# A decoder's second mixer: reading a sample's state with the state or with C as the stationary operand

## The chip, the cores and the metric

The kernel runs on one core of a Trainium2 chip. The metric is the device time of one execution in microseconds. The engines have one instruction queue each: TensorE (PE, its weight loads are PEld), VectorE (DVE), ScalarE (ACT), GpSimd (POOL) and SyncE (SP), which issues the transfers.

## The reference

The kernel does one inference step of a small decoder trunk for a prompt of 256 tokens and 8 sample tokens (T = 264): a first mixer (RWKV-7 and HGRN2), a channel mixer with 16384 single-neuron experts, a second mixer (Mamba-2), the channel mixer again, and a last norm. The change is in the second mixer's scan. For the samples, which are one token long, this is what it computes (32 heads of 64 values, 4 groups of 8 heads, state 128):

```python
s = s * jnp.exp(a_end)[..., None, None] + jnp.einsum('bsgn,bsgrp->bgrpn', bc, xc)
y = jnp.einsum('btgn,bgrpn->btgrp', cc, s)      # the reading, with the new state
```

The second line is the reading: for sample b and group g, the 512 values of the group (8 heads x 64) are products of the state, 128 x 512, with the group's column of C, 128 long. In f32 that is done in full precision.

## The kernel before

`ssm_scan` is one block in which all engines work through queues written out by hand. The states of the samples are in SBUF as `states`, [128 state, slot, 2048 values] with three slots; sample b uses slot b % 3. SyncE stores a state once it is updated, and loads that of sample b + 3 into the slot once reading b is done (`token_out`).

The prompt is done in 8 pieces, `work` = (half, group), and the 8 samples ride along, one for each piece. In iteration n TensorE's queue is:

- `log_rows(n + 1)`: 8 bf16 products that VectorE's `gaps(n + 1)` waits for
- `add(0, g)` and `grow(g)` for the first half of a group, or `carry(g)` for the second
- `spread(n + 1)`: 4 products (`outer_made`) that make the update of sample n + 1; VectorE's `update` adds each to the state (L2287), and the bank of every second one is then free for the next
- `outcome(n)`: 8 products, the prompt's result
- `outputs(n)`: the reading of sample n, after `updated` has come to 4 (n + 1)
- `add(1, g)` after the second half of a group

VectorE's queue in iteration n is `gaps(n + 1)`, then `end_state(g - 1)` and `begin_state(g)` for a first half, `update(n + 1)` and `finish(n)`. ScalarE takes an exponential of what `gaps` left, and GpSimd multiplies it with the mask (L2263). GpSimd scales each sample's state by its decay (L2260) ahead of the update.

The reading before (L2129) has C as the stationary operand. A column of C alone would give a row of 512 values on one partition, and rows of different samples would have to be on different ones. So C is laid into a mask: `c_mask[:, g, b, :]` is 32 columns, all zero but column 8 g + b. Four products of 512 columns for each sample, 32 in all, add up in one bank, `reading[0:32, 512]`, from the first sample to the last. The mask is cleared by GpSimd at the block's start (`c_cleared`) and filled by one strided copy of VectorE (L2320, `c_masked`), ahead of the two subtractions (L2324, L2326) that the first turning products of TensorE (L2103) wait for. At the end ScalarE copies the bank to SBUF (L2250, `read_copied`), TensorE turns the rows in four products (L2208, `read_turned`), and VectorE writes them to `y` in four copies (L2362). The block's end follows, and then `ssm_out`, the output projection.

The first mixer's samples are read in another form: `reads` in `hgrn_sample` (L1618) has the 128x128 state tile as the stationary operand and one column as the moving one.

The profile has two records of TensorE for each product in full-precision f32.

Of the kernel before, what the change touches and what calls it, by code (L numbers as in the profile page):

```python
# [13 lines left out]
P = 128  # L14
D_MODEL = 1024
SEQ = 256
DEC = 8
T = SEQ + DEC
KC = D_MODEL // P
RMS_EPS = 1e-6  # L20
SSM_SLOTS = 3


class Count:
# [6 lines left out]
    def inc(self, ins, by=1):  # L31

        ins.then_inc(self.sem, by)
        self.at += by
        return self.at
# [1721 lines left out]
GROUPS = 4  # L1757
INNER_TILES = 16
# [267 lines left out]
def ssm_scan(core, d, causal, c, xdt, s, states, y):  # L2026
# [10 lines left out]
    with ExitStack() as own:  # L2037
        x_tok = core.sb(own, "x_tok", [P, HALVES, INNER])
        x_stack = core.sb(own, "x_stack", [STACK, INNER], F32R)
        b_stack = core.sb(own, "b_stack", [STACK, 512])  # L2040
        b_masked = core.sb(own, "b_masked", [STACK, 2, 512], F32R)
        c_mask = core.sb(own, "c_mask", [P, GROUPS, DEC, GROUPS * DEC])
        sum_tok = core.sb(own, "sum_tok", [P, HALVES, HEADS])
        late = core.sb(own, "late", [P, HALVES, HEADS])
        last_end = core.sb(own, "last_end", [P, HEADS])
        grown = core.sb(own, "grown", [P, 2, 512])
        decay = core.sb(own, "decay", [P, 2, 8, P])
        state = core.sb(own, "state", [P, INNER])
        read_rows = b_stack[0:GROUPS * DEC, :]
        columns = Room(decay.rearrange("p a h t -> p (a h t)"))  # L2050
        stack_room = columns.take([P, INNER_TILES + GROUPS, STACK])
        columns_hi = stack_room.bitcast(F32R)
# [1 line left out]
        outer, row_banks, y_bank, wide, reading = banks[0:2], banks[2:4], banks[4], banks[5], banks[6]  # L2054
        small = banks[7]
        work = [(half, g) for g in range(GROUPS) for half in range(HALVES)]
        names = ("cb_made", "row_turned", "row_copied", "b_masked", "tok_turned", "tok_copied", "late_ready", "late_exp",
                 "late_made", "inside_made", "stack_cleared", "upper_made", "stack_made", "c_cleared", "c_masked", "read_copied", "read_turned", "outer_made", "updated", "decayed", "token_out", "rows_made", "gaps_made",
                 "gaps_exp", "weighted", "y_made", "y_copied", "state_added", "state_begun", "grow_made", "grow_exp",
                 "carry_made", "carry_used", "end_scaled", "state_ended")  # L2060
        counts = {name: Count(nc, name) for name in names}
        inc = lambda name, ins: counts[name].inc(ins)
        sem = lambda name: counts[name].sem
# [5 lines left out]
        with nc.Block() as block:  # L2069
# [16 lines left out]
            def _(pe):  # L2086
# [5 lines left out]
                for half in range(HALVES):  # L2092
                    for g in range(GROUPS):
                        last = pe.matmul(row_banks[half][:, g * P:(g + 1) * P], c[:, 16 + g, halves[half]],
                                         c[:, 20 + g, halves[half]], start=True, stop=True)
# [3 lines left out]
                for q in range(5):  # L2099
                    if q >= 2:  # L2100
                        pe.wait_ge(sem("row_copied"), q - 1)
                    for i in range(4):
                        last = pe.transpose(outer[q % 2][0:STACK, i * P:(i + 1) * P], stack_room[:, 4 * q + i, :],  # L2103
                                            core.ident)
                    inc("row_turned", last)
                for n, (dst, half, q, src, at) in enumerate(jobs):
                    if n >= 2:
                        pe.wait_ge(sem("tok_copied"), n - 1)
                    for i in range(4):
                        last = pe.transpose((y_bank, wide)[n % 2][:, i * P:(i + 1) * P], src[:, at + i, halves[half]],  # L2110
                                            core.ident)
# [11 lines left out]

                def outputs(b):
                    pe.wait_ge(sem("updated"), GROUPS * (b + 1))
                    if b == 0:
                        pe.wait_ge(sem("c_masked"), 1)
                    for g in range(GROUPS):
                        last = pe.matmul(reading[0:GROUPS * DEC, :], c_mask[:, g, b, :],  # L2129
                                         states[:, b % SSM_SLOTS, g * 512:(g + 1) * 512],  # L2130
                                         start=b == 0 and g == 0, stop=b == DEC - 1 and g == GROUPS - 1,
                                         skip_group_check=True)
                    inc("token_out", last)

                def log_rows(n):
# [55 lines left out]
                for n, (half, g) in enumerate(work):  # L2191
# [10 lines left out]
                    outputs(n)  # L2202
                    if half:
                        add(1, g)
                pe.wait_ge(sem("read_copied"), 1)
                pe.wait_ge(sem("grow_exp"), GROUPS)
                for i in range(4):
                    last = pe.transpose(small[:, 32 * i:32 * i + 32], read_rows[:, i * P:(i + 1) * P],  # L2208
                                        core.ident[0:GROUPS * DEC, 0:GROUPS * DEC])
                inc("read_turned", last)  # L2210

            @block.scalar
            def _(act):
                def mask_token(b):
                    if b >= 2:
                        act.wait_ge(sem("outer_made"), GROUPS * (b - 1))
                    inc("b_masked", act.activation(b_masked[:, b % 2, :], b_stack, ACT.Copy, scale=pick[0:STACK, b:b + 1]))

                act.wait_ge(core.stored.sem, stored0)
                act.wait_ge(sem("stack_cleared"), 1)  # L2220
                act.copy(columns_hi[:, 0:16, 0:DEC], xdt[:, :, SEQ:T])
                inc("upper_made", act.copy(columns_hi[:, 16:20, 0:DEC], c[:, 16:20, SEQ:T]))
                act.copy(columns_hi[:, 16:20, HEADS:HEADS + DEC], c[:, 16:20, SEQ:T])
                inc("upper_made", act.copy(columns_hi[:, 0:16, 2 * HEADS:STACK], xdt[:, :, SEQ:T]))
                for q in range(5):
                    act.wait_ge(sem("row_turned"), q + 1)
                    to = x_stack[:, q * 512:(q + 1) * 512] if q < 4 else b_stack
                    inc("row_copied", act.copy(to, outer[q % 2][0:STACK, :]))
                act.wait_ge(sem("row_copied"), 5)
                mask_token(0)  # L2230
                mask_token(1)
                for n, (dst, half, q, src, at) in enumerate(jobs):
                    act.wait_ge(sem("tok_turned"), n + 1)
                    inc("tok_copied", act.copy(dst[:, half, q * 512:(q + 1) * 512], (y_bank, wide)[n % 2][:, :]))
                    if n == 3:
                        act.wait_ge(sem("late_ready"), 1)
                        inc("late_exp", act.activation(late, late, ACT.Exp))
                        inc("late_exp", act.activation(last_end, last_end, ACT.Exp))
                for n, (half, g) in enumerate(work):
                    if 2 <= n + 1 < DEC:  # L2240
                        mask_token(n + 1)
                    act.wait_ge(sem("gaps_made"), n + 1)
                    inc("gaps_exp", act.activation(decay[:, n % 2], decay[:, n % 2], ACT.Exp))
                    if half == 0:
                        act.wait_ge(sem("grow_made"), g + 1)
                        if g >= 2:
                            act.wait_ge(sem("y_copied"), 2 * g - 2)
                        inc("grow_exp", act.activation(grown[:, g % 2, :], small[:, :], ACT.Exp))
                act.wait_ge(sem("token_out"), DEC)
                inc("read_copied", act.copy(read_rows, reading[0:GROUPS * DEC, :]))  # L2250

            @block.gpsimd
            def _(pool):
                pool.wait_ge(core.stored.sem, stored0)
                inc("c_cleared", pool.memset(c_mask, 0.0))
                for n, (half, g) in enumerate(work):
                    b, slot = n, n % SSM_SLOTS
                    pool.wait_ge(core.state_loaded[slot].sem, loaded0[slot] + 16 * (b // SSM_SLOTS + 1))
                    s = states[:, slot, :].rearrange("p (h v) -> p h v", h=HEADS)
                    inc("decayed", pool.tensor_tensor(  # L2260
                        s, s, a_all[:, b, :].unsqueeze(2).broadcast_to((P, HEADS, 64)), ALU.mult))
                    pool.wait_ge(sem("gaps_exp"), n + 1)
                    inc("weighted", pool.tensor_tensor(decay[:, n % 2], decay[:, n % 2],  # L2263
                                                       inside[:, half, g:g + 1, :].broadcast_to((P, 8, P)), ALU.mult))

            @block.vector
            def _(dve):
# [34 lines left out]
                def finish(n):  # L2302
# [13 lines left out]

                dve.wait_ge(core.stored.sem, stored0)
                inc("stack_cleared", dve.memset(stack_room, 0.0))
                dve.wait_ge(sem("c_cleared"), 1)
                inc("c_masked", dve.tensor_copy(  # L2320
                    c_mask.rearrange("p a b h -> p (a b h)")[:, 0:1024:GROUPS * DEC + 1].rearrange("p (a b) -> p a b", b=DEC),
                    c[:, 20:24, SEQ:T]))
                dve.wait_ge(sem("upper_made"), 1)
                dve.tensor_tensor(columns_hi[:, 0:16, HEADS:HEADS + DEC], xdt[:, :, SEQ:T], stack_room[:, 0:16, 0:DEC],  # L2324
                                  ALU.subtract)
# [6 lines left out]
                last = dve.tensor_copy(last_end, ends[:, 1])  # L2332
                inc("late_ready", last)
                for half in range(HALVES):
                    last = dve.tensor_tensor(inside[:, half], four(row_banks[half][:, :]),
                                             causal.broadcast_to((P, GROUPS, P)), ALU.mult)
# [20 lines left out]
                        update(n + 1)  # L2357
                    finish(n)
                end_state(GROUPS - 1)
                dve.wait_ge(sem("read_turned"), 1)  # L2360
                for i in range(4):
                    dve.tensor_copy(y[:, i:INNER_TILES:4, SEQ:T],  # L2362
                                    small[:, 32 * i:32 * i + 32].rearrange("p (g b) -> p g b", b=DEC))

def ssm_out(core, par, z, c, squares, y, hi, lo, root, x, first):
# [290 lines left out]
```

## Time and profile before

| | us |
|---|---|
| median of 3 runs | 2706.63 (2704.76 to 2706.95) |
| profiled execution | 2706.7 |
| its span, first to last instruction | 2704.9 |
| PE busy in the span | 2368.4 (88%) |
| DVE busy | 1751.6 (65%) |
| POOL busy | 1683.1 (62%) |
| ACT busy | 1104.3 (41%) |
| the scan's block in the span | 1589.4 to 1724.1 |

The busy shares are means over the whole span, most of which is the channel mixer. In the block of the scan they are others: PE is busy for 100.2 of its 134.7 us, DVE for 67.4. The granted clock of TensorE is given as a share of full speed: 1.00 is 2.4 GHz and 0.50 is 1.2 GHz, and a share between them is a mean over a stretch with both. Over the whole span it is 0.922.

### The profile page before, as it was taken

Reading aid. Unit: us, or ns where it says so; the run is one execution under the profiler, and the core shown is the slowest. Engines: PE = TensorE matmul, PEld = TensorE weight load, DVE = VectorE, ACT = ScalarE, POOL = GpSimd, SP = SyncE. Lnnn points to the kernel's source line nnn. Section 1 sums busy time; section 2 is a strip of 40 time slices with the busy share of each in tenths; the row PEclk is TensorE's granted clock in tenths of the full one; section 3 lists DMA queues with packets and bytes.
Section 4 is the critical chain, followed back from the end, with each engine's and each line's share of the span. In section 5 each row is a group of like instructions: output and inputs, shape, how many; then the busy total and the mean of one; then the engine's idle time right before and its main releaser. Section 6 shows DMA issues by size and latency. Waiting matters only on the chain. (4 is left out here: it accounts for less than half of the span.)

```text
span 2704.9 us, 46645 instructions
## 1 busy us (share of the span) xinstructions
PE 2368.4 (88%) x19032; PEld 2258.5 (83%) x19032; DVE 1751.6 (65%) x2751; ACT 1104.3 (41%) x1869; POOL 1683.1 (62%) x721
## 2 busy tenths in 40 slices
PE   6835946589999999999995978479999999999998
PEld 5814946579999999999995963279999999999998
DVE  5555337348767745888886644634966783688887
ACT  3401121334555444444443631133455544444443
POOL 5601203357866678888884744475876667888885
PEclk9965877789999999999997997699999999999999
DMA  4400000234544445555553443234554445555553
GB/s 161 142 31 1 1 35 32 67 120 162 179 142 148 141 161 183 180 180 181 182 182 92 156 145 144 81 102 158 171 172 141 148 142 171 180 180 182 182 182 126
DMA packets 101651, 369.69 MB, mean 137 GB/s; under 512 B 15328, under 2 KB 15680, under 8 KB 98112
## 3 DMA queue, kind: packets, MB, share of 16 engines
q1 hardware_dynamic: 101440, 366.71, 40.4%
q8 instruction: 152, 2.49, 0.4%
q14 instruction: 59, 0.48, 0.1%
HBM read 352.08 MB, written 14.58 MB: 136 GB/s over the span
## 5 line engine op out<-in xcount | busy, mean ns | idle before, releaser
L263 POOL TENSOR_TENSOR weights_halves<-weights_raw,weights_halves 128x1024 fp32r<-128x1024 f32 x638 | 1540.7, 2416 | 534.3 <-ACT weights_halves L255 533.6
L255 ACT CAST weights_halves<-weights_raw 128x1024 fp32r<-128x1024 f32 x638 | 669.8, 1051 | 981.1 <-PE peer L284 489.4
L768 DVE TENSOR_TENSOR gated<-acts,gated 128x264 fp32r<-128x264 f32 x256 | 615.8, 2407 | 127.1 <-ACT gated L658 127.1
L284 PE MATMUL peer<-ffn_in_hi,weights_halves 128*128 128x264 f32 x4608 | 646.5, 288 | 19.5 <-PEq L151 19.5
L284 PEld LDWEIGHTS peer<-ffn_in_hi,weights_halves 128*128 128x128 f32 x4608 | 589.8, 189 | 23.6 <-issue 23.6
L272 PE MATMUL peer<-gated,weights_halves 128*128 128x264 f32 x2048 | 583.2, 285 | 0.0
L270 PE MATMUL peer<-gated,weights_halves 128*128 128x264 f32 x2048 | 581.2, 284 | 0.0
L271 PE MATMUL peer<-gated,weights_halves 128*128 128x264 f32 x2048 | 579.9, 283 | 0.0
L271 PEld LDWEIGHTS peer<-gated,weights_halves 128*128 128x128 f32 x2048 | 385.9, 188 | 0.0
L270 PEld LDWEIGHTS peer<-gated,weights_halves 128*128 128x128 f32 x2048 | 385.5, 188 | 0.0
L272 PEld LDWEIGHTS peer<-gated,weights_halves 128*128 128x128 f32 x2048 | 384.4, 188 | 0.0
L284 PE MATMUL peer<-ffn_in_lo,weights_halves 128*128 128x264 f32 x2304 | 326.8, 285 | 0.0
L284 PEld LDWEIGHTS peer<-ffn_in_lo,weights_halves 128*128 128x128 f32 x2304 | 298.4, 189 | 0.0
L756 DVE TENSOR_TENSOR acts<-peer,acts 128x264 f32<-128x264 f32 (+44 forms) x178 | 59.2, 333 | 200.0 <-ACT peer L694 199.8
L284 PE MATMUL projected<-mix_in_hi,weights_halves 128*128 128x264 f32 x1120 | 156.2, 292 | 30.6 <-ACT weights_halves L255 10.8
L284 PEld LDWEIGHTS projected<-mix_in_hi,weights_halves 128*128 128x128 f32 x1120 | 147.1, 196 | 32.3 <-ACT weights_halves L255 11.2
L749 DVE TENSOR_TENSOR gated_room<-gated_room,peer 128x768 bf16<-128x768 bf16 x264 | 133.5, 547 | 0.0
L764 DVE TENSOR_TENSOR acts<-peer,acts 128x156 f32<-128x156 f32 (+21 forms) x132 | 99.0, 750 | 41.9 <-ACT acts L699 40.1
L622 PE MATMUL peer<-gated_room 128*128 128x128 bf16 x1584 | 113.9, 219 | 0.0
L658 ACT CAST gated<-acts 128x264 fp32r<-128x264 f32 x256 | 104.0, 408 | 0.0
L622 PEld LDWEIGHTS peer<-gated_room 128*128 128x128 bf16 x1584 | 91.0, 97 | 7.1
L284 PE MATMUL projected<-mix_in_lo,weights_halves 128*128 128x264 f32 x560 | 82.2, 291 | 0.0
(452 smaller groups left out, 2483.4 us busy)
## 6 DMA issues: line engine op xcount, KB each, us to landing
weights_raw<-in_up SPq DMA_DIRECT2D x256, 512.0 KB, 3.5
weights_raw<-in_down SPq DMA_DIRECT2D x256, 512.0 KB, 3.5
weights_raw<-in_ssm_w_in SPq DMA_DIRECT2D x40, 512.0 KB, 3.5
weights_raw<-in_w_q SPq DMA_DIRECT2D x32, 512.0 KB, 3.5
weights_raw<-in_ab_w_in SPq DMA_DIRECT2D x30, 512.0 KB, 3.5
weights_raw<-in_ssm_w_out SPq DMA_DIRECT2D x16, 512.0 KB, 3.6
states<-in_ssm_in SPq DMA_DIRECT2D x8, 1024.0 KB, 4.8
ssm_sample<-states SPq DMA_DIRECT2D x8, 1024.0 KB, 3.9
```

Of the source, the lines that this page charges most:

```text
L255: act.copy(self.halves[:, 0, slot, :], self.raw[:, slot, :]).then_inc(self.hi_made, 1)
L263: pool.tensor_tensor(self.halves[:, 1, slot, :], self.raw[:, slot, :], self.halves[:, 0, slot, :].bitcast(F32), ALU.subtract).then_inc(sel ...
L270: pe.matmul(out, hi, rhs_hi, start=start, stop=False, skip_group_check=True)
L271: pe.matmul(out, hi, rhs_lo, start=False, stop=False, skip_group_check=True)
L272: return pe.matmul(out, lo, rhs_hi, start=False, stop=stop, skip_group_check=True)
L284: ins = pe.matmul(out, self.halves[:, half, n % RING, at], both[side], start=start and half == 0 and side == 0 and k == 0, stop=stop and h ...
L622: last = pe.matmul(gate_banks[quad % 2][:, t * KEYS:(t + 1) * KEYS], one_hot[:, quad % 2, t // 2, :, t % 2], weighted[:, quad % 2, part, t ...
L658: core.gated_hi.inc(act.copy(a_hi[:, j % RING, :], acts[:, j, :]))
L749: last = dve.tensor_tensor(weighted[:, quad % 2, :, a], equal[:, a].unsqueeze(1).broadcast_to(shape), gates_t[:, :, pair].unsqueeze(2).bro ...
L756: core.tile_gated.inc(dve.tensor_tensor(acts[:, j, 0:done], projected[(SETS + j) % RING][:, 0:done], acts[:, j, 0:done], ALU.mult))
L764: core.gates_applied.inc(dve.tensor_tensor(to, got, to, ALU.mult))
L768: core.gated_lo.inc(dve.tensor_tensor(a_lo[:, j % RING, :], acts[:, j, :], a_hi[:, j % RING, :].bitcast(F32), ALU.subtract))
```

## The change

The operands of a reading change places. For each of the 16 tiles of 128 values of a sample's state, the tile is the stationary operand and one column of C the moving one, and the result is one column of 128 values: column 8 tile + b of the bank. So a reading is 16 products with one column instead of 4 with 512, 128 instead of 32 in all. The result is turned as `y` wants it, so the mask of C (a memset and a copy), the copy of the rows, the four turning products and three of the four last copies go.

```diff
-        c_mask = core.sb(own, "c_mask", [P, GROUPS, DEC, GROUPS * DEC])
-        read_rows = b_stack[0:GROUPS * DEC, :]
...
                 def outputs(b):
                     pe.wait_ge(sem("updated"), GROUPS * (b + 1))
-                    if b == 0:
-                        pe.wait_ge(sem("c_masked"), 1)
-                    for g in range(GROUPS):
-                        last = pe.matmul(reading[0:GROUPS * DEC, :], c_mask[:, g, b, :],
-                                         states[:, b % SSM_SLOTS, g * 512:(g + 1) * 512],
-                                         start=b == 0 and g == 0, stop=b == DEC - 1 and g == GROUPS - 1,
-                                         skip_group_check=True)
+                    for tile in range(INNER_TILES):
+                        last = pe.matmul(reading[:, tile * DEC + b:tile * DEC + b + 1],
+                                         states[:, b % SSM_SLOTS, tile * P:(tile + 1) * P],
+                                         c[:, 20 + tile // 4, SEQ + b:SEQ + b + 1], start=True, stop=True)
                     inc("token_out", last)
...
-                pe.wait_ge(sem("read_copied"), 1)
-                pe.wait_ge(sem("grow_exp"), GROUPS)
-                for i in range(4):
-                    last = pe.transpose(small[:, 32 * i:32 * i + 32], read_rows[:, i * P:(i + 1) * P],
-                                        core.ident[0:GROUPS * DEC, 0:GROUPS * DEC])
-                inc("read_turned", last)
...
-                act.wait_ge(sem("token_out"), DEC)
-                inc("read_copied", act.copy(read_rows, reading[0:GROUPS * DEC, :]))
...
-                inc("c_cleared", pool.memset(c_mask, 0.0))
...
-                dve.wait_ge(sem("c_cleared"), 1)
-                inc("c_masked", dve.tensor_copy(
-                    c_mask.rearrange("p a b h -> p (a b h)")[:, 0:1024:GROUPS * DEC + 1].rearrange("p (a b) -> p a b", b=DEC),
-                    c[:, 20:24, SEQ:T]))
...
-                dve.wait_ge(sem("read_turned"), 1)
-                for i in range(4):
-                    dve.tensor_copy(y[:, i:INNER_TILES:4, SEQ:T],
-                                    small[:, 32 * i:32 * i + 32].rearrange("p (g b) -> p g b", b=DEC))
+                dve.wait_ge(sem("token_out"), DEC)
+                dve.tensor_copy(y[:, :, SEQ:T], reading[:, 0:INNER_TILES * DEC].rearrange("p (a b) -> p a b", b=DEC))
```

## Rows read from the trace of the kernel before

**Rows 1.** Waits of the scan: waiter, releaser, us in total, times, longest.
```profile
DVE decay L2277 <- PE scan L2142: 30.5, 6, 6.3
```

**Rows 2.** Instructions in order of time, iterations 4 and 5: start, us, engine, line.
```profile
1683.37 4.85 PE L2129 MATMUL scan<-states,c_mask 128*32 128x512 f32 x8
...
1688.15 0.62 PE L2142 MATMUL scan<-log_parts,pick_bf 96*128 96x128 bf16 x8
...
1688.61 1.11 PE L2185 MATMUL scan<-c,state 128*128 128x128 f32 x8
1688.81 2.16 DVE L2277 TENSOR_SCALAR decay<-scan,sum_tok 128x128 f32<-128x128 f32 x8 [4.63 <-PE scan L2142]
...
1690.89 2.57 DVE L2287 TENSOR_TENSOR states<-scan,states 128x512 f32<-128x512 f32 x4
...
1692.64 1.96 PE L2177 MATMUL scan<-decay,x_tok 128*64 128x128 f32 x16
...
1694.53 4.39 PE L2129 MATMUL scan<-states,c_mask 128*32 128x512 f32 x8
...
1698.85 1.13 PE L2155 MATMUL scan<-weights_halves_room 128*128 128x512 f32 x2
...
1704.00 2.08 PE L2155 MATMUL scan<-weights_halves_room 128*128 128x512 f32 x2 [3.58 <-DVE state L2300]
```

**Rows 3.** Stretches: length, PE, PEld, DVE, ACT, POOL busy, clock, DMA share, GB/s.
```profile
1589.38:1724.07 134.69, 100.19 (x436) 48.08 (x436) 67.40 (x135) 26.54 (x43) 49.48 (x17) 0.77 0.30 116
...
1626.68:1630.79 4.11, 4.11 (x10) 0.91 (x8) 0.69 (x1) 0.00 (x0) 3.60 (x2) 0.86 0.54 223
1637.49:1643.02 5.53, 5.53 (x11) 1.12 (x9) 0.69 (x1) 0.00 (x0) 3.25 (x1) 0.64 0.40 166
...
1717.79:1721.34 3.55, 3.55 (x10) 0.80 (x9) 1.29 (x2) 0.00 (x0) 0.00 (x0) 1.00 0.00 0
sum 36.83, PE 36.83 PEld 7.70 DVE 6.13 ACT 0.00 POOL 21.58; mean PE 4.60 PEld 0.96 DVE 0.77 ACT 0.00 POOL 2.70
```

**Rows 4.** Stretches: the first mixer's products; ahead of reading 2, in it, behind its rise.
```profile
424.60:429.80 5.20, 5.20 (x24) 5.11 (x24) 2.71 (x5) 2.25 (x2) 0.00 (x0) 0.50 0.13 54
...
1648.40:1655.10 6.70, 6.27 (x26) 3.32 (x25) 3.27 (x5) 2.88 (x4) 2.29 (x1) 0.50 0.05 21
...
1655.20:1658.50 3.30, 3.30 (x6) 0.67 (x5) 0.69 (x1) 0.00 (x0) 3.30 (x1) 0.50 0.70 281
1658.60:1661.00 2.40, 2.40 (x14) 0.92 (x13) 0.00 (x0) 0.00 (x0) 0.15 (x1) 1.00 0.00 0
```

**Rows 5.** L1618 by its line: ns shortest/median/longest, first and last start.
```profile
L1618 PEld LDWEIGHTS reads<-small,sample_states x64: 192/333/333, 427.9 to 467.8; 128*128 128x128 f32 x64
L1618 PE MATMUL reads<-small,sample_states x64: 169/250/352, 428.1 to 467.8; 128*128 128x1 f32 x64
```

**Rows 6.** Weight loads in order of time, at 0.50 and at 1.00.
```profile
427.88 1.83 PEld L1618 LDWEIGHTS reads<-small,sample_states 128*128 128x128 f32 x8
...
1589.88 1.86 PEld L2094 LDWEIGHTS scan<-c 128*128 128x128 f32 x16
```

**Rows 7.** In order of time: `log_rows` at 0.50, `outcome` at 1.00.
```profile
1613.35 1.08 PE L2142 MATMUL scan<-log_parts,pick_bf 96*128 96x128 bf16 x8
...
1716.77 1.09 PE L2177 MATMUL scan<-decay,x_tok 128*64 128x128 f32 x16
```

**Rows 8.** The block's start in order of time.
```profile
1590.37 3.65 POOL L2260 TENSOR_TENSOR states<-states,a_all 128x2048 f32<-128x2048 f32 x1
1590.92 3.15 DVE L2320 COPY c_mask<-c 128x32 f32<-128x32 f32 x1
...
1591.54 2.62 DVE L2324 TENSOR_TENSOR decay<-xdt,decay 128x128 fp32r<-128x128 f32 x1
```

**Rows 9.** L2343 by its line: ns shortest/median/longest.
```profile
L2343 DVE TENSOR_TENSOR weights_halves_room<-x_tok,late x2: 2284/3768/5252, 1609.2 to 1614.2; 128x2048 f32<-128x2048 f32 x2
```

**Rows 10.** The last copies to `y`, in order of time.
```profile
1723.18 0.47 DVE L2362 COPY y<-scan 128x32 f32<-128x32 f32 x4
```

More of the change, by code:

```diff
@@ L2057, in ssm_scan @@
         names = ("cb_made", "row_turned", "row_copied", "b_masked", "tok_turned", "tok_copied", "late_ready", "late_exp",
-                 "late_made", "inside_made", "stack_cleared", "upper_made", "stack_made", "c_cleared", "c_masked", "read_copied", "read_turned", "outer_made", "updated", "decayed", "token_out", "rows_made", "gaps_made",
+                 "late_made", "inside_made", "stack_cleared", "upper_made", "stack_made", "outer_made", "updated", "decayed", "token_out", "rows_made", "gaps_made",
                  "gaps_exp", "weighted", "y_made", "y_copied", "state_added", "state_begun", "grow_made", "grow_exp",
```

## The prediction

> **What bounds the kernel now.** I read four views in this order: the waits of the scan, one pair of its iterations in order of time, the stretches of the eight readings with their granted clock, and the one place of the trace where TensorE already does a product with one moving column. The whole scan takes 134.7 us of 2704.9 (1589.4 to 1724.1, [rows 3]), so nothing in this change can move more than that part.
>
> In the scan the longest wait of VectorE is for `log_rows` of TensorE [rows 1]. The order of time says why [rows 2]: a reading (L2129, 4.85 us) ends at 1688.15, behind it in TensorE's queue stands `log_rows` (L2142, 0.62), which releases VectorE's `gaps` (2.16), then `update` (L2287, 2.57), which releases the last `outer` products, then `outcome` (L2177, 1.96) and the next reading. After an odd reading the chain is `add` (L2155, 1.13), `log_rows`, `gaps`, `end_state`, the next `add` at 1704.00. So a reading lies on the path in every iteration: a microsecond more in it is a microsecond more in the kernel. What is hidden is only what TensorE does while VectorE is in `gaps`: `carry` (1.11) and the first two `outer` products.
>
> The eight readings, each from its first product to the next work in the queue, take 36.83 us: from 5.53 down to 3.55 [rows 3]. In the last the granted clock is 1.00 (2.4 GHz), in the first 0.86. A reading has 8 records (two for each product of full-precision f32), so 0.44 us a record at 2.4 GHz. In the second, the longest, it is 0.64. The third says why: 0.50 (1.2 GHz) from 1655.2 to 1658.5, in which TensorE does nothing but stream the reading's 512 columns, then 1.00 from 1658.6 [rows 4]. Ahead of it, from 1648.4 to 1655.1, TensorE is busy for 6.27 of 6.70 us with `add`, `grow`, `outer` and `outcome`, and the clock stays at 0.50. The reading itself is what brings this scan its full clock, and it brings it for what comes behind too.
>
> **The reading.** Four products of 512 columns become 16 of one column, whose stationary operand is a 128x128 tile. That is 32 records a reading for 8. The trace has this very shape, the reads of the first mixer (L1618): stationary 128x128 f32, moving 128x1 f32, 64 records for 32 products [rows 5]. Eight of them at 1.2 GHz have their weight loads in 1.83 us [rows 6], the last of 0.333: (1.83 - 0.333)/7 = 0.214 us a record. At 2.4 GHz the nearest row is L2094, 16 loads of 128x128 f32 in 1.86 with the last of 0.192: 0.111 a record. The weight load sets this time, not the one column: the products with 128 columns just ahead have the same spacing. So a reading costs between 32 x 0.111 = 3.6 us and 32 x 0.214 = 6.8 us, and before it was 3.55 at the full clock. In work alone the two forms are equal, and everything turns on the clock.
>
> **The clock.** From 424.6 to 429.8 TensorE is busy 5.20 of 5.20 us and the weight loads 5.11, first with 16 records of 128 columns, then with 8 of one column, and the clock is 0.50 to the end and stays there [rows 4]. So loads with one column behind them do not bring the level up as streaming 512 columns does. The new readings hold nothing else, and the work between them did not bring it up either (1648.4 to 1655.1, [rows 4]). I take 0.214 a record for all eight: 8 x 6.83 = 54.6, against 36.8: **+17.8 us**. The bounds are 8 x 3.55 = 28.4 (-8.4) and this.
> The Trainium skill ("TensorE: Matmul & The Clock Gate", the table at its end) tells to keep TensorE continuously busy to get the full clock. By that rule alone the new readings, whose loads follow each other without a gap, would keep the clock, and the time would be the rival "kept" below. The row of 424.6 to 429.8 does not agree with it for this kind of work.
>
> **What follows each reading** ran at 2.4 GHz and now runs at 1.2 GHz. `log_rows` at the low level is 1.08 against 0.62 [rows 7], +0.46 after readings 0 to 5: 2.8. `add` is 2.08 at the low level against 1.13 [rows 2], +0.95 after readings 1, 3, 5 and 7: 3.8. `outcome` is 1.96 against 1.09 [rows 7]: +0.9 for iteration 7. `carry` has no row at 1.2 GHz; 8 records at 0.214 are 1.7 against 0.9, so +0.8, which counts only in iteration 6, where nothing covers it; in the other three it stands under `gaps` (2.16 us; after `log_rows` the doubled `carry` and first `outer` product need 1.7 + 0.4, so the cover just suffices; if it does not, 0.5 each). The second pair of `outer` products and part of `outcome` 3 were partly at the full clock: 1.1 in all, an estimate from the 0.87 between 1.96 and 1.09. Sum: 2.8 + 3.8 + 0.9 + 0.8 + 1.1 = **+9.4 us**; bounds 0 (clock kept) and 11 (with 0.5 for each `carry`).
>
> **The start.** The memset and the strided copy into `c_mask` go. The copy took 3.15 us, but it ended at 1594.07, when GpSimd's L2260 (1590.37 to 1594.02) ended, and L2324 behind it ended at 1594.16 [rows 8]. L2324 has two inputs in SBUF like L2343, and of L2343's two equal runs the one beside a run of L2260 took 5.25 us, the other 2.28 [rows 9]. So L2324 will wait for GpSimd by itself, and the 3.15 us are not won. GpSimd's memset (0.95) stood ahead of L2260; if the state had landed by then, all moves up by up to 0.95. Bounds 0 and -2.6 (L2324 not held up); I take -0.3.
>
> **The end.** ScalarE's copy and the four turning products go; VectorE was waiting for `add` 7 meanwhile, so they were hidden. Its four copies (0.47, [rows 10]) become one of 128x128 out of PSUM, at least 0.21 by the time of one of 64 columns and at most the 0.69 of one of 512. Nothing queues behind the wait for `token_out` but the end of the block. -0.1, bounds -0.3 and +0.2. The loads of the next states wait for `token_out`; they start as late after the reading as before, and GpSimd's next use comes behind `gaps`, so they stay hidden.
>
> **Stretches that still win the clock.** After readings 0, 2, 4 `log_rows`, `carry` and `outer` now stand end to end for some 3.4 us, and after 6 `carry` and `outcome` do. The rise in [rows 4] came after as much streaming. I take it that two of these four bring the level up, and that TensorE does some 3.6 us of its work at half speed less in each, which then takes 1.8: 2 x 1.8 = -3.6 us; bounds 0 and -10 (all four, with more of the readings behind them).
>
> **Sum.** The profiled execution took 2706.7 us (span 2704.9), the median of the runs is 2706.63, so they can be used alike. 2706.7 + 17.8 + 9.4 - 0.3 - 0.1 - 3.6 = **2730 us**. A measurement of this kernel tells some 0.2% (5.4 us) from no change.
>
> **Rivals.**
> - Kept: the loads count as work for the clock, and the level stays as it was. Then a reading at the full level is 32 x 0.111 = 3.55, as the last one is now (3.55), and 36.83 stays: 2706.7 - 0.3 - 0.1 = 2706 us; with some 1% more a record it would be 2708. For it: TensorE has no gap in a reading. Against: 424.6 to 429.8. Chance 0.09.
> - Faster: the one-column records are bound by the load, and the load costs 0.111 at either level. The readings then take 28.4, and with the clock elsewhere as before the time is 2698 us. It decides below 0.123 a record: (36.83 - 5.4)/256. Against it stands 0.214. The Trainium skill (same page, "LDWEIGHTS (loading the stationary operand)") gives the load as columns/1.2 ns, the same at both levels, which is this rival; the trace does not agree, with 333 ns a load at 0.50 and 192 at 1.00. Chance 0.04.
> - Half: all four end-to-end stretches bring the level up and most of a next reading runs at 2.4 GHz (-3.3 each, beside 0.9 of `outcome`): 2733.6 - 4 x 4 = 2718 us. Chance 0.12.
> - More: `carry` is not covered (+1.6), no stretch wins the clock, and the level rises some 7 us of streaming later in the output projection: 2733.6 + 1.6 + 7 = 2742 us. Chance 0.05.
> - The forecast, with its own range of 2723 to 2737: 0.70.
>
> Slower by over 0.2% are the forecast, half and more, with 0.01 lost at the edge: 0.86; within 0.2%: 0.09; faster: 0.05. The range of 2712 to 2738 leaves out kept, faster and more.
>
> **What would show it.** The reading's group: 256 records, most loads of 333 ns, a reading some 6.8 us. The granted clock of the readings: 0.50 but for one to three short stretches, against 0.86, 0.64 and 1.00 in [rows 3]. `log_rows` at 1.08 and `add` at 2.08 nearly throughout. L2324 still ending with GpSimd's L2260. The prediction is wrong if a reading's loads show 192 ns in most of them, or if the scan is not 20 us longer.

## The result, and the profile after

The changed kernel takes 2734.13 us (median of 7 runs, 2727.99 to 2745.99), the kernel before in the same comparison 2706.95. The ratio is 1.0098, with a 95% interval of 1.0076 to 1.0120: slower by 1.0%. The profiled execution took 2732.59 us, its span is 2729.9, 25.0 longer than before.

The block of the scan now reaches from 1590.73 to 1748.51. Here it is with the eight readings, as stretches; the columns are those of [rows 3].

```profile
1590.73:1748.51 157.78, 125.89 (x624) 98.92 (x624) 66.99 (x132) 25.95 (x42) 48.47 (x16) 0.59 0.26 100
...
1628.16:1635.01 6.85, 6.85 (x35) 6.85 (x33) 0.69 (x1) 0.00 (x0) 3.58 (x2) 0.50 0.33 134
...
1710.43:1716.76 6.33, 6.33 (x34) 6.33 (x33) 1.06 (x2) 0.00 (x0) 4.18 (x2) 0.55 0.41 166
1730.37:1737.21 6.84, 6.84 (x34) 6.84 (x33) 0.69 (x1) 0.00 (x0) 0.00 (x0) 0.50 0.33 134
1741.11:1745.00 3.89, 3.89 (x35) 3.89 (x33) 1.29 (x2) 0.00 (x0) 0.00 (x0) 0.92 0.00 0
sum 51.31, PE 51.31 PEld 51.31 DVE 6.50 ACT 0.00 POOL 20.91; mean PE 6.41 PEld 6.41 DVE 0.81 ACT 0.00 POOL 2.61
```

The block is 157.78 us long where it was 134.69, +23.1, and the readings 51.31 where they were 36.83, +14.5. So 8.6 us more lie in the work between them. Six of the eight readings run at 0.50 from end to end, and weight loads fill them. The last has most of the full level, and it is within 0.35 us of the old form's last (3.55).

The clock over the block, as stretches of the same kernel:

```profile
1628.20:1704.20 76.00, 67.14 (x306) 54.55 (x305) 27.55 (x61) 7.86 (x10) 27.30 (x9) 0.50 0.33 123
...
1704.30:1707.60 3.30, 3.30 (x19) 2.93 (x19) 2.16 (x8) 0.09 (x1) 0.00 (x0) 0.50 0.64 201
1707.70:1711.00 3.30, 2.67 (x24) 1.80 (x24) 3.27 (x6) 0.87 (x1) 2.35 (x2) 1.00 0.27 109
1737.30:1741.70 4.40, 4.40 (x28) 3.84 (x27) 1.10 (x2) 0.00 (x0) 0.00 (x0) 0.50 0.02 4
1741.80:1745.10 3.30, 3.30 (x31) 3.30 (x32) 0.78 (x2) 0.00 (x0) 0.00 (x0) 1.00 0.00 0
```

For 76 us TensorE is busy 88% of the time and the level stays at 0.50. That answers to 0.86, 0.64 and 1.00 in [rows 3]. It rises twice, and both times TensorE has just streamed without a gap: `log_rows`, `carry` and two `outer` products to 1707.6, `carry`, `outcome` and the first 0.6 us of the last reading to 1741.7.

In order of time, what stands behind the first two readings, and the block's end:

```profile
1628.16 6.99 PE L2125 MATMUL scan<-c,states 128*128 128x1 f32 x32
...
1635.01 1.01 PE L2137 MATMUL scan<-log_parts,pick_bf 96*128 96x128 bf16 x8
...
1635.82 2.02 PE L2180 MATMUL scan<-c,state 128*128 128x128 f32 x8
...
1638.37 1.29 DVE L2273 TENSOR_TENSOR states<-scan,states 128x512 f32<-128x512 f32 x2 [0.15 <-PE scan L2119]
...
1649.19 2.05 PE L2150 MATMUL scan<-weights_halves_room 128*128 128x512 f32 x2
...
1747.01 0.69 DVE L2286 TENSOR_TENSOR state<-scan,state 128x512 f32<-128x512 f32 x1 [4.43 <-PE scan L2150]
1747.62 0.28 DVE L2343 COPY y<-scan 128x128 f32<-128x128 f32 x1
1747.73 0.33 SPq L2081 DMA_DIRECT2D ssm_prompt<-state  x1
```

`carry` (L2180) takes 2.02 us for 1.11, but VectorE waits for the first `outer` product only 0.15 us: the cover by `gaps` just held. `add` (L2150) is 2.05 for 1.13. At the end the four copies are one of 0.28, but the block ends with the issue of the prompt state's store behind it, 1.50 us after the start of L2286 as before.

And the start, in order of time:

```profile
1591.86 3.62 POOL L2246 TENSOR_TENSOR states<-states,a_all 128x2048 f32<-128x2048 f32 x1 [8.12 <-DMA states<-in_ssm_in]
...
1592.86 2.77 DVE L2306 TENSOR_TENSOR decay<-xdt,decay 128x128 fp32r<-128x128 f32 x1 [0.54 <-ACT decay L2211]
...
1595.88 0.49 PE L2101 MATMUL scan<-ident,decay 128*72 128x128 f32 x3 [2.63 <-DVE decay L2308]
```

The copy of 3.15 us is gone, and L2306, which was L2324, takes 2.77 us and ends with GpSimd's instruction. GpSimd itself waits for the state's transfer, no longer for its memset.

### The profile page after: what moved, and what is told of

Its sections match the earlier page's. It is cut to its first block and busy times, and to the rows that moved or that the text cites. A ratio compares the mean times of both kernels' runs of the same rounds, so it can differ in the third digit from the quotient of the medians.

```text
span 2729.9 us, 47014 instructions
## 1 busy us (share of the span) xinstructions
PE 2396.2 (88%) x19220; PEld 2311.0 (85%) x19220; DVE 1750.7 (64%) x2747; ACT 1103.2 (40%) x1868; POOL 1681.6 (62%) x720
## 5 line engine op out<-in xcount | busy, mean ns | idle before, releaser
L284 PEld LDWEIGHTS peer<-ffn_in_hi,weights_halves 128*128 128x128 f32 x4608 | 590.0, 189 | 23.6 <-issue 23.6
```

What stands on the lines that cost most here:

```text
L284: ins = pe.matmul(out, self.halves[:, half, n % RING, at], both[side], start=start and half == 0 and side == 0 and k == 0, stop=stop and h ...
```

## The experiments

The theory on record: the loads of a reading with one column behind them don't bring TensorE's level up, the streaming of before did, and the loss is time at 1.2 GHz, in the readings and behind them. The rival: the loss lies in the work itself, 128 products and their loads for 32. Each kernel was timed beside the kernel before; the medians of that were 2706.01 (e1 to e4) and 2706.67 us (e5 to e8).

**e1: the same loads, with 128 columns each.** Each product streams the 128 columns of C that end with the sample's own; their outputs overlap so that each one's last column is left standing.

```diff
-                    for tile in range(INNER_TILES):
-                        last = pe.matmul(reading[:, tile * DEC + b:tile * DEC + b + 1],
-                                         states[:, b % SSM_SLOTS, tile * P:(tile + 1) * P],
-                                         c[:, 20 + tile // 4, SEQ + b:SEQ + b + 1], start=True, stop=True)
+                    for tile in reversed(range(INNER_TILES)):
+                        at = (DEC - 1 - b) * INNER_TILES + tile
+                        last = pe.matmul(reading[:, at:at + P], states[:, b % SSM_SLOTS, tile * P:(tile + 1) * P],
+                                         c[:, 20 + tile // 4, SEQ + b + 1 - P:SEQ + b + 1], start=True, stop=True)
...
-                dve.tensor_copy(y[:, :, SEQ:T], reading[:, 0:INNER_TILES * DEC].rearrange("p (a b) -> p a b", b=DEC))
+                for b in range(DEC):
+                    at = (DEC - 1 - b) * INNER_TILES + P - 1
+                    dve.tensor_copy(y[:, :, SEQ + b], reading[:, at:at + INNER_TILES])
```

> The changed kernel, but each of the 16 products of a reading has 128 moving columns (the sample's column of C and the 127 before it) where it had one; the loads are the same 256 records. The clock theory (a load with one column behind it doesn't bring the level up, streaming does): the level rises in the readings as it did before, the eight readings come to 37 to 41 us from 51, and the time to 2707 to 2712 us. The rival that the loss lies in the work itself (128 weight loads and products for 32): 128 times the columns can't be quicker, 2733 us or more, readings at 51 us or more.

Measured: 2707.84 us, ratio to before 1.0009 (0.9999 to 1.0018), so the same as before; by the two ratios that is 0.9%, some 24 us, less than with one column. The copy to `y` at the end is eight copies here, one for each sample. The profile is that of the shortest of ten runs (2702.88 us), 5 us below the median. Stretches of its first two readings, of the last, and their sum:

```profile
1626.49:1630.57 4.08, 4.08 (x35) 4.07 (x34) 0.69 (x1) 0.00 (x0) 3.59 (x2) 0.89 0.55 225
1636.09:1639.76 3.67, 3.67 (x34) 3.67 (x33) 1.06 (x2) 0.00 (x0) 3.67 (x2) 1.00 0.70 281
...
1713.99:1717.66 3.67, 3.67 (x34) 3.67 (x33) 1.29 (x2) 0.00 (x0) 0.00 (x0) 1.00 0.00 0
sum 34.28, PE 34.28 PEld 34.25 DVE 6.50 ACT 0.00 POOL 21.42; mean PE 4.29 PEld 4.28 DVE 0.81 ACT 0.00 POOL 2.68
```

The loads are the same 256 records, and the work between them is the same. With 128 times the columns the readings take 34.3 us for 51.3, because the level rises in them. The rival falls here: neither the number of loads nor that of products makes the loss. The sum lies below the 37 to 41 us expected, and even below the 36.83 of before, but it is the sum of the shortest run; the median is inside the 2707 to 2712 us expected.

**e2: one product for each reading.** 15 of 16 tiles are not read; the samples' rows of `y` are then those of the first tile throughout.

```diff
-                    for tile in range(INNER_TILES):
+                    for tile in range(1):
...
-                dve.tensor_copy(y[:, :, SEQ:T], reading[:, 0:INNER_TILES * DEC].rearrange("p (a b) -> p a b", b=DEC))
+                dve.tensor_copy(y[:, :, SEQ:T], reading[:, 0:DEC].unsqueeze(1).broadcast_to((P, INNER_TILES, DEC)))
```

> The changed kernel with one product for each sample's reading in place of 16; the other 15 tiles' readings are left out (the samples' rows of y are those of the first tile throughout). It shows what the rest of the scan costs without a reading. The clock theory: the rest stays at the low level, so the time is that of the changed kernel less its readings, 2734 - 51.3 + 3.4 (eight short readings) = 2686 us, and 13 us above the kernel before less its own (2707 - 36.8 + 3.4 = 2673.6). The rival that the work behind a reading was slowed by the reading's loads in TensorE's queue: 2674 us.

Measured: 2678.56 us, between the two numbers, so the median doesn't decide. The four runs are two of 2675 and two of 2682 us (mean granted clock 0.921 against 0.918 and 0.919), and the profile is of the longest, 2682.17. Its block, as one stretch:

```profile
1591.99:1699.51 107.52, 74.20 (x384) 49.47 (x384) 67.67 (x131) 26.16 (x42) 48.50 (x16) 0.68 0.37 146
```

Its own short readings take 3.39 us. The block before less its readings plus these is 134.69 - 36.83 + 3.39 = 101.3; the changed one in the same way is 157.78 - 51.31 + 3.39 = 109.9. Here it is 107.5. So with hardly any reading in TensorE's queue, 6.2 of the 8.6 us between the two are still lost in this execution. That fits the theory: the work between the readings was fast in the kernel before because the readings had brought the level up. The 2.4 us that come back fit a level of 0.68 over the block against 0.59: the other work stands closer together, and the level rises more often. But the two shorter runs are 7 us below this one, 1 to 2 us above the rival's 2674, and have no profile. So e2 by itself decides nothing; e1, e3 and e4 do.

**e3 and e4: TensorE fed where it waits.** Both forms get extra products of 512 columns into a bank that is free then; nothing reads them.

```diff
+                def warm(products, exps):
+                    pe.wait_ge(sem("tok_copied"), len(jobs))
+                    if exps:
+                        pe.wait_ge(sem("grow_exp"), exps)
+                    else:
+                        pe.wait_ge(sem("late_ready"), 1)
+                    for _ in range(products):
+                        pe.matmul(small[:, :], b_tok[:, 0, 0:P], x_tok[:, 0, 0:512], start=True, stop=True)
...
                 def spread(b):
                     for g in range(GROUPS):
+                        if b and b % 2 == 0 and g == 2:
+                            warm(1, b // 2)
...
                     if half == 0:
+                        warm(4 if g else 3, g)
                         add(0, g)
```

On the kernel before:

> The kernel before, with extra products (f32, 512 columns, results unused) where TensorE waits for VectorE: 3 or 4 ahead of add(0, g), 1 ahead of the second pair of outer products of odd iterations; nothing of the result changes. The clock theory: the level stays at 1.00 through the scan, the readings come to 28 to 30 us from 36.8, add, outcome and outer lose their low-level share, 2687 to 2697 us. The rival (the level is not what sets the time, the extra products only stand in the queue): 2707 to 2720 us.

Measured: 2690.62 us, ratio 0.9946 (0.9929 to 0.9962). The clock from 1625 to 1707 us, and the sum of its eight readings:

```profile
1625.00:1707.00 82.00, 75.91 (x365) 32.95 (x362) 46.73 (x104) 13.91 (x18) 38.04 (x13) 1.00 0.40 154
...
sum 28.42, PE 28.42 PEld 6.39 DVE 7.25 ACT 0.00 POOL 22.15; mean PE 3.55 PEld 0.80 DVE 0.91 ACT 0.00 POOL 2.77
```

Work added to the bounding engine's queue makes the kernel 15 us faster. This is the level's price for the kernel before, taken with the reading untouched: 8.4 us in the readings, the rest around them (the block is 117.05 us).

On the changed kernel:

> The changed kernel with the same extra products as e3. The clock theory: they raise the level ahead of the readings, but a reading of one-column products lets it fall again, in it or behind it; readings 30 to 45 us from 51, 2700 to 2722 us, and above e3 by 5 us or more. The rival that the loss lies in the work itself: 2734 us or more.

Measured: 2710.32 us, ratio 1.0013 (1.0002 to 1.0024), 20 us above e3 with the same extra products. Its eight readings sum to 40.87 us. Stretches of the first four:

```profile
1628.84:1635.69 6.85, 6.85 (x34) 6.85 (x33) 0.69 (x1) 0.00 (x0) 3.25 (x1) 0.50 0.33 134
1642.12:1645.71 3.59, 3.59 (x34) 3.59 (x33) 1.43 (x3) 0.00 (x0) 3.59 (x2) 1.00 0.71 292
1656.74:1663.17 6.43, 6.43 (x35) 6.43 (x34) 0.69 (x1) 0.00 (x0) 5.00 (x2) 0.54 0.40 163
1669.51:1673.11 3.60, 3.60 (x35) 3.60 (x33) 1.43 (x3) 0.00 (x0) 3.60 (x2) 1.00 0.71 291
```

Every second reading is caught at the full level: 32 records in 3.59 us, 0.112 each, beside 0.214 for the same instructions at 1.2 GHz. Behind such a reading the level falls, though TensorE has had no gap before and goes on into the extra products. Four stretches: at 1.00 from ahead of the second reading to behind it, that reading alone, the extra products that follow, and from there into the third reading:

```profile
1640.20:1647.00 6.80, 6.80 (x61) 5.45 (x60) 2.72 (x5) 0.00 (x0) 5.81 (x2) 1.00 0.42 163
1642.20:1645.60 3.40, 3.40 (x31) 3.40 (x32) 1.34 (x3) 0.00 (x0) 3.40 (x2) 1.00 0.75 308
1647.10:1650.30 3.20, 3.20 (x7) 1.54 (x6) 2.83 (x10) 0.00 (x0) 0.00 (x0) 0.50 0.77 305
1650.60:1657.20 6.60, 5.87 (x35) 3.17 (x34) 3.83 (x7) 2.88 (x4) 1.41 (x1) 1.00 0.00 0
```

The extra products bring the level up again, and it falls a second time at 1657.2, half a microsecond into the third reading. That one comes so early in the reading that its cause is open. In e3 the queue is the same but for the form of the readings, and there the level stays at 1.00 through all of this.

**e5: the start.** In the changed kernel GpSimd's first scaling of a state waits for the two subtractions.

```diff
             def _(pool):
                 pool.wait_ge(core.stored.sem, stored0)
+                pool.wait_ge(sem("stack_made"), 1)
```

> The changed kernel, with one wait more: GpSimd's first scaling of a state waits until VectorE's two subtractions at the block's start are done (stack_made). The theory that these stood behind GpSimd's instruction and so took the gain of the dropped copy: TensorE's first turning products start 2.7 us into the block, not 5.2, and the time is 2.3 us less than that of the changed kernel (2732). The rival that something else (ScalarE's copies) sets the start: no change, 2734.

Measured: 2728.50 us, ratio 1.0094 (1.0074 to 1.0113). The ratio's interval is too wide to tell 2 us (0.0008) from the changed kernel's 1.0098; the trace tells it. In order of time:

```profile
1589.45 0.28 PE L2086 MATMUL scan<-ident,log_sum 32*128 32x32 f32 x2 [1.02 <-PEq L1857]
...
1591.58 0.29 DVE L2307 TENSOR_TENSOR decay<-xdt,decay 128x128 fp32r<-128x128 f32 x1 [0.54 <-ACT decay L2211]
...
1592.12 1.04 PE L2101 MATMUL scan<-ident,decay 128*72 128x128 f32 x8 [0.16 <-DVE decay L2309]
```

The subtraction takes 0.29 us for 2.77, the turning products start 2.67 us into the block for 5.15, and the block takes 155.27 for 157.78: -2.5 us.

**e6 to e8: the best of it.** e6 is the kernel before with the extra products of e3 and the wait of e5; e7 is e1 with both; e8 is e3 again, on the chip of e6.

> The kernel before with the extra products of e3 and the wait of e5. Both theories are about separate places, so the gains should add up: 2690.6 - 2.3 = 2688 us. Here the copy into c_mask still stands ahead of the subtractions; without GpSimd beside it it should take under 0.5 us. The rival (the copy is slow by itself): 2690.6 us.

> The kernel of e1 (states stationary, 128 moving columns) with the extra products of e3 and the wait of e5. The clock theory: at the full level throughout, 32 records of 0.111 are 3.57 us a reading, that of e6 3.55, so the time is that of e6 within 1.5 us, 2687 to 2690. The rival (loads cost something beyond their time): 2693 us or more.

> e3 once more, on the same chip as e6, so that the wait's share can be told: 2690 us, 2.3 above e6.

Measured:

| | us, median | ratio to before, 95% interval |
|---|---|---|
| e6 | 2688.15 | 0.9931 (0.9918 to 0.9944) |
| e7 | 2690.76 | 0.9942 (0.9929 to 0.9955) |
| e8 | 2689.93 | 0.9937 (0.9924 to 0.9950) |

e6 beats both kernels, by 0.7% and 1.7%. The wait's share, 1.8 us between e6 and e8, is not told apart by the intervals; in the traces the block is 113.5 us in e6 and 116.7 in e8. In e6 the copy into `c_mask`, with no GpSimd instruction beside it, shows what it costs by itself. In order of time:

```profile
1593.47 0.13 DVE L2333 COPY c_mask<-c 128x32 f32<-128x32 f32 x1
...
1594.63 1.04 PE L2103 MATMUL scan<-ident,decay 128*72 128x128 f32 x8 [0.15 <-DVE decay L2339]
```

The turning products start 2.67 us into the block with the copy in place, as in e5 without it.

e7 is 2.6 us above e6 and 0.8 above what was expected (2690 at most), still nearer to that than to the rival's 2693; its block is 115.80 us, 2.3 above that of e6. Two things make that up. Its first reading was at the low level in large part: 5.6 us from its first record to `log_rows`, where e6's took 3.9. The seven others take 3.67 us each, where e6's take 3.55, though the level is 1.00 throughout:

```profile
1628.40:1706.40 78.00, 70.85 (x509) 51.05 (x507) 43.97 (x105) 11.35 (x14) 32.12 (x11) 1.00 0.41 155
```

So at equal clock the new operands with 128 columns cost 0.12 us a reading, 0.8 us in these seven; the rest is the clock of the first. The same stretch shows that this form, with the extra products, holds the level.

## Why the prediction was right

**The mechanism.** The step on which the sign rests is that one-column products don't bring TensorE's level up. It is right: e1 and e4 show it by experiment. But the row it was read off ([rows 4], 424.6 to 429.8) doesn't carry it. The first 3.5 of its 5.2 us are products of 128 columns, and they didn't bring the level up either. The same pair of groups 7.5 us later did end in a rise, 0.9 us into the one-column reads. In the kernel before, in order of time, and as stretches:

```profile
432.09 3.79 PE L1477 MATMUL level<-right,left 128*128 128x128 f32 x16 [2.29 <-DVE right L1433]
435.66 1.40 PE L1618 MATMUL reads<-small,sample_states 128*128 128x1 f32 x8
...
432.10:436.40 4.30, 4.30 (x21) 4.30 (x21) 4.25 (x7) 1.53 (x2) 0.00 (x0) 0.50 0.00 0
436.60:443.40 6.80, 5.94 (x52) 5.81 (x52) 6.76 (x9) 1.44 (x2) 2.96 (x2) 1.00 0.00 0
```

One row out of eight such pairs was taken, and a row with a rise would have argued the other way. So the choice of 0.214 a record for all readings was right, but the evidence named for it didn't settle it, and some luck was in it. The rule of the Trainium skill ("TensorE: Matmul & The Clock Gate", the table at its end), a continuously busy TensorE gets the full clock, would have given the rival "kept", 2706 us. A reading of 6.85 us in which PE and PEld are busy for 6.85 stays at 0.50. In the block of the changed kernel the level rose twice, both times behind products that stream more than one column, and never behind one-column products alone. e3 and e4 show the other half, that such readings don't hold the level either: with the same extra products it stays at 1.00 in e3 and falls in e4.

**The readings.** +17.8 was forecast with all eight at 0.214 a record, less the share of -3.6 for rises. Measured +14.5: six full ones at 6.84 or 6.85, one of 6.33, and the last of 3.89.

**What follows them.** +9.4 was forecast, +8.6 came, with the gain of the rises in it. `add` was foreseen at 2.08 and took 2.05, `log_rows` 1.08 and 1.01 to 1.06. `carry` was foreseen as eight records of 0.214, 1.7 us, and from its start to that of the next product it takes 1.67 (1705.08 to 1706.75); the 2.02 of its row has the end of its last product in it. That `carry` stays under `gaps` was said to hold just so, and VectorE waits 0.15 us.

**The rises.** "Two of these four" was a guess, and two of the four stretches named did it. Forecast and measured agree by number; the choice of two was luck. What each is worth was put at 1.8 us for both alike. The first took 0.5 us off the reading behind it (6.33) and 0.9 off `outcome` (1.09 for 1.98), the second 3.0 off the last reading (3.89). By the rows, 17.8 + 9.4 - 3.6 = 23.6 stands against 14.5 + 8.6 = 23.1.

**The start and the end.** -0.3 and -0.1 were forecast. The start gained nothing: first turning product 5.15 us into the block, before 4.99. The reason given for the small gain was right, as e5 shows, but GpSimd could not start earlier than the state's transfer let it (8.12 us of waiting for the DMA). The end gained nothing, since the store behind `end_state` sets it.

**What is left.** The block accounts for 23.1 of the 25.0 us in the spans; the scan starts 1.3 us later. The medians are 27.2 apart. The runs of the changed kernel spread with their mean granted clock: 2727.99 us at 0.910, 2732.59 to 2734.13 at 0.909, two of 2735.5 at 0.907, 2745.99 at 0.902. So the level does not rise at the same places in each run; where, only the one profile of each kernel shows.

The rivals "kept" and "faster" fell by the rows of the readings, 0.50 at 0.214 a record. "Faster" had a load of the same length at both levels, and so has the Trainium skill (same page, "LDWEIGHTS (loading the stationary operand)"), which gives one length, columns/1.2 ns, for either level; the trace disagrees, as e4 has the same instruction at 0.112 and 0.214. "Half" and "more" didn't come. One number in "kept" is a slip: 1% more a record is 256 x 0.111 x 0.01 = 0.3 us, which doesn't make 2708 of 2706; nothing rests on it.

## What to carry to other kernels

Where a stage's TensorE work has gaps, ask which instruction brings the clock up before replacing it, and read the clock behind it too: a product that streams many columns may be paying for its neighbours. Swapping stationary and moving operands to stream one column left the time at equal clock all but unchanged (3.59 for 3.55 us a reading) and lost 1% through the clock. Where such a stage waits anyway, streaming unused columns in the gaps can win more than the change set out to (e3, 15 us), and an instruction that looks slow (3.15 us) can be one that stands behind another engine (0.13 alone).

## What the runs showed of the hardware that was not expected

- Products with 128 columns behind each 128x128 f32 load take hardly longer than with one: 32 records in 3.67 us at 1.00 (e1) against 3.59 (e4). And they bring the level up: it rises in six of e1's eight readings, and the other two are at 1.00 throughout.
- TensorE can be busy 67 of 76 us at 1.2 GHz without the level ever rising.
- e1's block took 131.52 us in its profile, 3.2 less than before, though the medians are equal. That run was the shortest of its ten, 5 us below their median, so this may not hold for the others. After its first reading the level stayed up through the next, while it had fallen in between before. Why was not settled.
